# Norm sums of layer 0 by products of bf16 squares, and six small moves of work in an eight-core encoder step

### What is the reference?

```python
def rms_norm(x, g):
    xf = x.astype(jnp.float32)
    y = xf * lax.rsqrt(jnp.mean(xf * xf, axis=-1, keepdims=True) + EPS)
    return (y * g.astype(jnp.float32)).astype(x.dtype)

def even_mixer(h, pos0, hist_pool, w_in, w_out, a_w_s, a_b_s, a_ln_g, a_ln_b, b_pool_w, b_scale):
    z = h @ w_in
    a = jax.nn.gelu(z[..., :2 * A_WIDTH])
    u = a[..., :A_WIDTH]
    v = layer_norm(a[..., A_WIDTH:], a_ln_g, a_ln_b)
    ya = chunk_gating(u, v, a_w_s, a_b_s)                  # products over blocks of 128 frames
    pooled = multiscale_pool(z[..., 2 * A_WIDTH:] with its history, pos0)
    yb = jnp.einsum("ntgc,gcd->ntgd", pooled, b_pool_w) * b_scale
    return jnp.concatenate([ya, yb], axis=-1) @ w_out, v, ...

for layer in range(DEPTH):            # 4
    h = rms_norm(x, norm_mix_g[layer])
    x = x + (even_mixer if layer % 2 == 0 else odd_mixer)(h, ...)
    h = rms_norm(x, norm_ffn_g[layer])
    x = x + jnp.square(jax.nn.relu(h @ w_ff1[layer])) @ w_ff2[layer]
return rms_norm(x, final_norm_g), ...
```

### What was edited?

All norm sums that are made in layer 0's tiles become direct: mix 2, mix 3, mix 4 and ffn 0 are added to mix 0, mix 1 and ffn 1, which were direct already. Their eight products are spread between chunks of the output projection, ScalarE makes the squares in two groups of four with copies of Z between (tile 1: all eight ahead of the third copy), and GpSimd sums nothing for them. Beside that: the pooling weights get a semaphore of their own; in layer 2 the product for mix 4 and its row of 1/sqrt are taken one tile later; in the first MLP unit of an even layer VectorE alternates between adding an output chunk to x and multiplying a chunk of norm ffn 1; and in odd layers GpSimd's sum for ffn 0 stands ahead of a weight load instead of behind it.

```diff
--- before.py
+++ after.py
@@ -385,6 +385,7 @@
     GM = cnt("gmask_landed", 16)
     TBL = cnt("table_cell_written")
     GWT = cnt("gate_weights_landed", 16)
+    PWT = cnt("pool_weights_landed", 16)
     LNT = cnt("lntab_landed", 16)
     STP = cnt("pool_state_landed", 16)
     STC = cnt("c_state_landed", 16)
@@ -468,7 +469,7 @@
 
     def direct(l, which, j):
 
-        return which == "xe" or l % 2 == 0 and which == "ffn" and j == 1 or l == 0 and which == "mix" and j < 2 or which == "fin" and j in (0, NT - 1)
+        return which == "xe" or l % 2 == 0 and which == "ffn" and j == 1 or l == 0 and which == "mix" and j < 2 or l == 0 and (which, j) == ("ffn", 0) or l == 0 and (which, j) == ("mix", 2) or l == 0 and which == "mix" or which == "fin" and j in (0, NT - 1)
 
     def sum_key(l, which, j):
         return (l, which, "sqd", j, KC - 1) if direct(l, which, j) else (l, which, "sq", j)
@@ -609,7 +610,7 @@
                 ins.then_inc(*GRP.inc((l, "rowsum", v)))
 
         def poolw(l, j, n):
-            slab_wait((l, "EC"))
+            w.wait_ge(PWT, l)
             for g in range(4):
                 b = newbank((l, "poolw", j, g), AEV, (l, "yb", j, g))
                 w.wait_ge(DMX, (l, "pooled", j, g))
@@ -643,14 +644,30 @@
                         ins = pe.matmul(PS(bank[(l, "Z", j, g)], 16, c0=T0), lhsT=RA(slot_of[(l, "Z")], k, g),
                                         rhs=hs(k, T0 + 3 * 512 + 80, 16), start=(k == 0), stop=(k == KC - 1))
                     ins.then_inc(*GRP.inc((l, "Zx", j, g)))
-            if (l, j) not in ((0, 1), (0, NT - 1)):
+            if l > 0 and j != 1:
                 for which, i in even_squares(l, j, False):
                     norm(l, which, i)
-            if j > 0:
-                wout_even(l, j - 1, range(0 if (l, j) == (0, 1) else 4, 8))
-            if (l, j) in ((0, 1), (0, NT - 1)):
-                for which, i in even_squares(l, j, False):
-                    norm(l, which, i)
+            if (l, j) == (2, 2):
+                norm(l, "mix", 4)
+            if l == 0 and j > 1:
+                which, i = even_squares(l, j, False)[0]
+                for k in range(4):
+                    norm_part(l, which, i, k)
+                for o in range(4, 8):
+                    wout_even(l, j - 1, range(o, o + 1))
+                    if o < 6:
+                        norm_part(l, which, i, 2 * o - 4)
+                        norm_part(l, which, i, 2 * o - 3)
+            elif (l, j) == (0, 1):
+                wout_even(l, 0, range(0, 2))
+                for k in range(4):
+                    norm_part(l, "mix", 2, k)
+                wout_even(l, 0, range(2, 6))
+                for k in range(4, KC):
+                    norm_part(l, "mix", 2, k)
+                wout_even(l, 0, range(6, 8))
+            elif j > 0:
+                wout_even(l, j - 1, range(4, 8))
             for c in range(4):
                 proj(l, "U", j, c, OUT0[l], AEV, (l, "u", j, c))
                 if late and c % 2 == 1:
@@ -974,23 +991,32 @@
             ng = len(vgroups(l, j))
             if l == 0 or j > 0:
                 v_gelu(l, j)
-            if (l, j) != (0, 1):
+            if l == 0 and j > 1:
+                for k in range(4):
+                    square_k(l, *even_squares(l, j, False)[0], k)
+            elif (l, j) != (0, 1):
                 for which, jj in even_squares(l, j, False):
                     squares(l, which, jj)
             for g in range(4):
                 if (l, j, g) == (0, 0, 2):
                     for k in range(0, 4):
                         square_k(l, "mix", 1, k)
-                if (l, j) == (0, 1) and g >= 2:
-                    for k in range(4 * g - 8, 4 * g - 4):
+                if (l, j, g) == (0, 1, 2):
+                    for k in range(KC):
                         square_k(l, "mix", 2, k)
+                if l == 0 and j > 1 and g == 2:
+                    for k in range(4, KC):
+                        square_k(l, *even_squares(l, j, False)[0], k)
                 zcopy(l, j, g)
             if (l, j) == (0, 0):
                 for k in range(4, KC):
                     square_k(l, "mix", 1, k)
                 rstd(l, "mix", 1)
-            for which, jj in even_squares(l, j, False):
-                rstd(l, which, jj)
+            if (l, j) == (2, 2):
+                rstd(l, "mix", 4)
+            if (l, j) != (2, 1):
+                for which, jj in even_squares(l, j, False):
+                    rstd(l, which, jj)
             if l > 0 and j == 0:
                 rstd(l, "mix", 3)
             table(AF.Gelu_apprx_tanh)
@@ -1700,9 +1726,9 @@
                     prev = (p, j)
                     if p == 0 and i == 0:
                         if l % 2 == 0:
-                            add_x(l, ("W",), NT - 1, range(0, 4))
-                            norm(l, "ffn", 1)
-                            add_x(l, ("W",), NT - 1, range(4, KC))
+                            for o in range(KC):
+                                add_x(l, ("W",), NT - 1, range(o, o + 1))
+                                norm_k(l, "ffn", 1, o)
                             v_rows5(l)
                         else:
                             add_x(l, ("W2",), NT - 2, range(6, 8))
@@ -1767,7 +1793,7 @@
                 i, b = l // 2, slot_base(name)
                 pool.dma_start(out=ring[:, b:b + 1024], in_=wTm_d[:, i * 1024:(i + 1) * 1024]).then_inc(*GWT.inc((l, 0)))
                 pool.dma_start(out=ring[:, b + 1024:b + 2048], in_=wTs_d[:, i * 1024:(i + 1) * 1024]).then_inc(*GWT.inc((l, 1)))
-                pool.dma_start(out=ring[:, b + 2048:b + 2560], in_=poolw_d[:, i * 512:(i + 1) * 512]).then_inc(*SLAB[s].inc(name))
+                pool.dma_start(out=ring[:, b + 2048:b + 2560], in_=poolw_d[:, i * 512:(i + 1) * 512]).then_inc(*PWT.inc(l))
                 pool.dma_start(out=ring[:, b + 2560:b + 4096].bitcast(F32), in_=btab_d[:, i * 768:(i + 1) * 768]).then_inc(*SLAB[s].inc(name))
                 return
             dst = ring[:, s * SLOTW:(s + 1) * SLOTW]
@@ -1867,6 +1893,8 @@
             early = 3 if (l, j) == (0, NT - 1) else 2 if l == 0 and j > 0 else 1
             rest = []
             for which, jj in even_squares(l, j, False):
+                if direct(l, which, jj):
+                    continue
                 n = norm_span(l, which, jj)[1]
                 rest.append(((l, which, jj), n, sq_terms(n, [(l, which, jj, k) for k in range(KC)]), (l, which, "sq", jj)))
                 for k in range(1, early):
@@ -1898,9 +1926,9 @@
                 if s == 22:
                     load(1)
                 if s == 28:
+                    norm(l, "ffn", 0)
+                if s == 30:
                     load(1)
-                if s == 30:
-                    norm(l, "ffn", 0)
                 if s == 37:
                     norm(l, "ffn", 1)
             load(2)
```

### Where does the old version spend its time?

One profiled execution on the slowest core, in us unless ns is written; L12 is line 12 of the kernel. 1 busy time (PEld: TensorE's weight loads), 2 busy tenths in 40 slices (PEclk: granted clock), 3 DMA queues, 4 the chain that ended last, 5 costly groups with the idle time before them and its releaser, 6 DMA issues.

```text
span 3070.3 us, 46366 instructions; the slowest of 8 cores (3058.4 to 3070.3 us)
## 1 busy us (share of the span) xinstructions
PE 2959.2 (96%) x15883; PEld 1431.3 (47%) x15883; DVE 1732.3 (56%) x2684; ACT 981.3 (32%) x1932; POOL 548.4 (18%) x469
## 2 busy tenths in 40 slices
PE   7889999999999999999999999999999999999998
PEld 3344445444344545445444445454444445445444
DVE  6887533347556773333686674343574667533347
ACT  4443111123553331111344431111346534211123
POOL 3223000013321220000331130000242213100012
PEclk9999999999999999999999999999999999999999
DMA  9042214041551303123030323041125303213013
GB/s 224 14 59 32 39 18 57 1 56 18 114 101 27 51 8 55 23 35 56 8 64 1 60 31 55 1 57 28 28 51 121 71 14 56 35 21 56 7 22 124
DMA packets 117970, 145.76 MB, mean 47 GB/s; under 512 B 12208, under 2 KB 90944, under 8 KB 117488
## 3 DMA queue, kind: packets, MB, share of 16 engines
q0 software_dynamic: 79360, 107.21, 22.7%
q1 hardware_dynamic: 38384, 35.58, 4.3%
HBM read 205.41 MB, written 11.90 MB: 71 GB/s over the span
## 4 chain that ended last, share of the span: by engine, by line
PE 82%; DVE 8%; issue 4%; DMA 2%; ACT 2%; POOL 1%; another core or an unknown queue 1%; SPq 0%; DVEq 0%; ACTq 0%; POOLq 0%
PE ps L827 31%; PE ps L793 30%; PE ps L598 11%; PE ps L688 3%; DVE h_sb L1276 3%; PE ps L709 2%; PE ps L627 2%; DVE ws L1692 2%; PE ps L699 2%; PE ps L725 1%; POOL acc L1799 1%; DMA ring<-w_in_odd 1%; DVE x_sb L1288 1%; DMA ring<-w_in_even 1%
## 5 line engine op out<-in xcount | busy, mean ns | idle before, releaser
L827 PE MATMUL ps<-ws,ring 128*128 128x512 bf16 (+5 forms) x5088 | 1036.1, 363 | 11.5 <-DVE x_sb L1288 5.9
L793 PE MATMUL ps<-h_sb,ring 128*128 128x512 bf16 (+5 forms) x5120 | 1034.1, 362 | 10.9 <-DVE ws L1476 10.9
L1288 DVE TENSOR_TENSOR x_sb<-ps,x_sb 128x512 f32<-128x512 f32 (+5 forms) x880 | 513.4, 639 | 625.8 <-PE ps L827 599.9
L1199 ACT ACTIVATE ws<-ps 128x512 f32<-128x512 f32 (+5 forms) x640 | 359.7, 562 | 1364.6 <-PE ps L793 1310.9
L793 PEld LDWEIGHTS ps<-h_sb,ring 128*128 128x128 bf16 x5120 | 501.1, 98 | 529.4 <-issue 14.1
L827 PEld LDWEIGHTS ps<-ws,ring 128*128 128x128 bf16 x5088 | 496.5, 98 | 537.6 <-issue 32.5
L1692 DVE TENSOR_TENSOR ws<-ws 128x512 bf16<-128x512 f32 (+3 forms) x624 | 466.6, 748 | 421.8 <-ACT ws L1199 420.8
L598 PE MATMUL ps<-h_sb,ring 128*128 128x512 bf16 (+7 forms) x2240 | 467.5, 365 | 14.4 <-DMA ring<-w_in_odd 6.0
L598 PEld LDWEIGHTS ps<-h_sb,ring 128*128 128x128 bf16 x2240 | 217.2, 98 | 249.7 <-issue 33.1
L1276 DVE SCALAR_TENSOR_TENSOR h_sb<-x_sb,ptab_sb,nrs 128x512 bf16<-128x512 f32 (+6 forms) x328 | 308.3, 971 | 20.7 <-ACT nrs L917 20.5
L1799 POOL TENSOR_TENSOR acc<-acc,sqb 128x512 f32<-128x512 f32 (+8 forms) x205 | 272.7, 1330 | 125.5 <-ACT sqb L881 108.0
(11 more groups left out here) (161 smaller groups left out, 1279.0 us busy)
## 6 DMA issues: line engine op xcount, KB each, us to landing
ring<-w_ff POOLq DMA_DIRECT2D x64, 1024.0 KB, 11.0
ws<-ws SPq DMA_DIRECT2D x96, 135.0 KB, 2.8
ring<-w_in_odd POOLq DMA_DIRECT2D x10, 1024.0 KB, 12.7
ring<-w_in_even POOLq DMA_DIRECT2D x6, 1024.0 KB, 16.0
yT<-x_sb SPq DMA_DIRECT2D x6, 1024.0 KB, 4.2
ring<-w_out_even POOLq DMA_DIRECT2D x4, 1024.0 KB, 29.6
x_sb<-xin POOLq DMA_DIRECT2D x2, 2048.0 KB, 50.2
ring<-w_out_odd POOLq DMA_DIRECT2D x4, 1024.0 KB, 14.2
```

What stands on the lines that cost most here:

```text
L793: ins = pe.matmul(PS(b, n), lhsT=RA(s, k, c % 4), rhs=hs(k, c0, n), start=(k == 0), stop=(k == KC - 1))
L827: ins = pe.matmul(PS(bs[o - o0], n), lhsT=RB(s, k % 4, o), rhs=ACTB(k, n), start=(k == 0), stop=(k == KC - 1))
L1199: act.activation(out=RT(q, n), in_=PS(bank[(l, "1", p, j, c)], n), func=AF.Relu).then_inc(*AEV.inc((l, "relu", p, j, c)))
L1288: dve.tensor_tensor(out=xs(o, c0, n), in0=PS(bank[(l, *name, "mm", j, o)], n), in1=xs(o, c0, n), op=ALU.add).then_inc(*XUP.inc((l, *name, ...
```

### How fast was the old version?

| what | before |
|---|---|
| median of 3 runs | 3072.44 us (3069.15 to 3615.04) |
| the profiled execution | 3072.01 us |
| its span, slowest core (cores: 3058.4 to 3070.3) | 3070.3 us |
| TensorE matmul busy | 2959.2 us (96%) |
| VectorE busy | 1732.3 us (56%) |
| ScalarE busy | 981.3 us (32%) |
| GpSimd busy | 548.4 us (18%) |
| chain that ended last: TensorE, VectorE, issue | 82%, 8%, 4% |

### What happened to the run time?

| what | before | after |
|---|---|---|
| median of 3 runs | 3072.44 us | 3043.55 us (3042.28 to 3046.34) |
| the profiled execution | 3072.01 us | 3046.34 us |
| its span, slowest core | 3070.3 us | 3044.7 us |
| TensorE matmul busy, instructions | 2959.2 us, 15883 | 2959.0 us, 15911 |
| GpSimd busy | 548.4 us | 516.5 us |

What follows compares the result with a forecast made beforehand. The prediction took TensorE, busy for 96% of the span, to bound the kernel. Its terms, 2.8 - 1 + 1 - 1 - 6 - 5 = about -9 us, gave 3063 us, range 3053 to 3073 us.

Steps and rivals of the forecast that it cites:

- the odd layers: In the odd layers, the order of GpSimd's sum and the weight load was worth nothing.
- the first MLP unit: First MLP tile of layers 0 and 2: alternating VectorE's adds and norm removes waits of 3.0 and 2.9 us; -5 us.
- layer 2: Taking mix 4's product one tile later removes most of a 7.7 us wait for GpSimd's sum; -6 us.
- Layer 0: Start to the MLP of layer 0: 28 more matmuls, 6 us in all, against shorter waits; +1.8 us.
- tile 4: Layer 0, tile 4: the wait of 8.3 us shrinks by about 1 us.
- Tile 1: Layer 0, tile 1: VectorE sets the end and added products mostly fill existing waits; +1 us.
- way to end slower: ScalarE's copies wait behind squares, VectorE's chain slips in layer 0, all 6 us are paid, only layer 2 gains; 3076 us.
- tiles 2 and 3: Layer 0, back to back on TensorE: some 2.8 us of products paid, less about 1 us of V-projection waits.
- The separate semaphore of the pooling weights: At the start, the pool-weight wait is hidden behind a later transfer; no gain was counted.

### Why the forecast of 9 us less was too small

**The main cause.** The gain, but for some 2 us at most, comes from three small moves of order, and not from the norm sums on TensorE. The moves are: in odd layers GpSimd's sum for the norm ahead of the MLP's first tile stands ahead of a weight load; in the first MLP unit of an even layer VectorE alternates between adds and norm chunks; in layer 2 one norm product is taken a tile later. The three alone gave a ratio of 0.9915 (0.9895 to 0.9934), the full change on the same chip 0.9915 (0.9898 to 0.9932), and the direct sums alone -0.3 us up to the start of the last MLP unit. Of the 29.5 us that the stages of the trace lost, 10.7 us lie in the first MLP unit of layers 0 and 2, 9.3 us in the odd layers between the last convolutions and the MLP, 6.8 us in tile 1 of layer 2, 2.0 us in the tiles of layer 0.

**The step that failed: the odd layers.** The forecast said that GpSimd's sum for ffn 0 ahead of a weight load instead of behind it "is worth nothing", and gave no reason. It was worth 9.3 us, and 9.9 us with that move alone (4.8 and 5.1 us; 9.3 us if counted from the very last convolution block). In the trace before, GpSimd works its queue in order: the sum begins at 973.87 us, right behind the load at 972.93 us. The load waited 43.39 us for TensorE to finish with a ring slab, the sum behind it couldn't begin, ScalarE had both square buffers full and was idle for 13.83 us, and TensorE then waited 2.47 us for ScalarE's copy of a projection, and 1.25 and 0.64 us for VectorE behind it. Those waits were in the trace before, under ScalarE's and VectorE's names (4.7 us for the copies in the two layers); the forecast priced no wait of the odd layers. Two steps back from the row stood the line that the move shifts.

**A term of the right kind, mis-sized: the first MLP unit.** The forecast took 5 us for both layers, by TensorE's waits of 3.0 and 2.9 us for VectorE's adds. The full change gave 4.3 and 6.4 us, the alternation alone 3.9 and 5.9 us. TensorE's waits in the two units came to 3.2 and 4.0 us (a wait of 1.06 us ahead of a norm product in layer 2 had not been counted) and fell to 0 and 0.5 us, 6.7 us in all. Some 3.5 us more is TensorE's own clock. Before, after the wait of 2.93 us in layer 2 the next 32 matmuls of 352 columns took 7.44 us at a granted clock of 0.64 (a mean over 1778 to 1787 us of the two levels, 1.2 and 2.4 GHz); without the wait they took 4.93 us at 1.00. Before, all eight cores were slow in that place of layer 2 (6.25 to 7.88 us). In layer 0, 5 of the 8 cores paid 7.47 us instead of 5.79 us; the other three took 5.79 us behind the same wait of 3.0 us, and no run here shows why. The Trainium skill, "TensorE: Matmul & The Clock Gate", Part 1 (What's actually happening), says that the engine's clock is granted by how busy it has been, so that idle time is followed by matmuls at half speed. In layer 2 the traces agree, with 7.44 against 4.93 us.

**Right: layer 2.** The wait of 7.7 us for GpSimd's sum was to give back about 6 us and not all, because the pooling matmuls can't pass VectorE's last pooled product, which would end only about 1.3 us earlier. Tile 1 fell by 6.8 us with that move alone and in the full change. Waits of 0.84, 0.49 and 0.81 us were left with the move alone, the last of them for that pooled product.

**Layer 0: nearly even, on the other side of zero.** The forecast was +1.8 us: 28 more matmuls at 0.22 us, against shorter waits. Measured at the start of the MLP: -2.0 us in the full change's trace, -0.1 us with the sums alone. Tile by tile the products were paid where they were expected (tile 2 +0.3 us, tile 3 +1.3 us, against +1.8 us for the two), and tile 4 gained 0.7 us, by a bank wait that fell from 8.3 to 6.3 us. Tile 1 was taken as +1 us and gave -2.8 us in the full change's trace and -1.4 us with the sums alone: VectorE's chain, which sets its end, had run beside GpSimd's adds, and without them it is shorter. Four row-normalising operations took 3.73 us before and 1.92 us after, two products for the state rows 3.03 and 1.29 us. The forecast's way to end slower, at 3076 us, didn't come: tiles 2 and 3 together rose by 1.7 us. That figure was not the sum of the terms it priced either, as 6 us of products against 6 us in layer 2 leave 3072 us, and it lay outside the stated range of 3053 to 3073 us.

**The start and the intervals.** The separate semaphore of the pooling weights was taken to be worth nothing, as a later transfer hides it; V of tile 1 begins at 54.4 us before and at 54.1 us after. The first 220 us differ by 2 us between traces of kernels that are the same there, which is as much as layer 0's forecast term, so the direct sums' worth is not known closely: the measures run from a gain of some 2 us (start of layer 0's MLP) to a loss of 1.5 us (mean span with the sums alone, 3065.7 against 3064.2 us).

### What carries over to other kernels?

A wait is to be followed back past the engine that its row names: here two in-order queues with two buffers between them handed a stall on, and TensorE's wait "for ScalarE" was GpSimd standing at a load. So put work that others wait for ahead of a queued load that has to wait for a slot, even where no row shows the two together. Price a wait of TensorE with the matmuls behind it: in layer 2 waits of 1.06 and 2.93 us cost another 2.5 us of slower matmuls, and in layer 0 a wait of 3.0 us cost another 1.7 us on five cores and nothing on three.

### What did the runs show of the hardware?

Three kinds of VectorE operations that read SBUF took about twice as long beside GpSimd's adds: the four row-normalising ones, the two products for the state rows (3.03 against 1.29 us in tile 1) and the norm's multiplies. The same normalising operation of four rows (L1387 before, L1413 after) in tile 4 of layer 0, with GpSimd adding and without:

```profile
190.68 4.83 DVE L1387 TENSOR_SCALAR ws<-ws,small 128x512 bf16<-128x512 f32 x4 [3.02 <-POOL small L1834]
```

```profile
187.47 2.16 DVE L1413 TENSOR_SCALAR ws<-ws,small 128x512 bf16<-128x512 f32 x4 [1.26 <-POOL small L1860]
```

And the norm's multiply of eight chunks, both before, in tile 1 with GpSimd idle and in the MLP's first unit beside its adds (242.59 to 252.44 us):

```profile
94.41 5.38 DVE L1276 SCALAR_TENSOR_TENSOR h_sb<-x_sb,ptab_sb,nrs 128x512 bf16<-128x512 f32 x8
```

It took 5.38 us there, and 10.45 us for the same eight chunks in the MLP's first unit, while VectorE's adds from PSUM beside GpSimd's kept 0.62 us each. Singly, a multiply is recorded with 0.75 us in tile 1, and with a median of 1.75 us in the MLP's first unit. The Trainium skill, "SBUF — State Buffer", section "Who interferes with whom", says that GpSimd shares an SBUF port pair with VectorE's second one, and that a VectorE instruction with two SBUF inputs contends with a GpSimd instruction that reads SBUF; the traces agree, with a mean of 1.31 against 0.67 us for one such multiply. Yet it paid only where VectorE was the last to finish. With the direct sums alone, which take all of GpSimd's adds out of layer 0's tiles at the price of 28 matmuls, tile 1 fell by 1.4 us and tile 4 by 0.7 us, tiles 2 and 3 rose by 0.3 and 1.3 us, and the whole was worth 0.3 us up to the last MLP unit.
